# Expert passes of 32 tokens on four column tiles in place of 64 tokens on two, with twins for three of twelve weight buffers

## The chip, the core and the metric

The kernel runs on one core of a Trainium2 chip. Its engines are TensorE (PE, with its weight loads PEld), VectorE (DVE), ScalarE (ACT), GpSimd (POOL) and SyncE (SP); each runs its own queue of instructions in order and waits on semaphores. Transfers between HBM and SBUF are issued from SP, ACT or POOL and run on 16 DMA engines. The metric is device time of one execution in microseconds.

## The reference, cut to what matters

One decoder layer on 320 tokens (a prompt of 256, and 8 sequences of 8 new tokens), D = 1024, all in float32. A token mixer runs first and is not touched. Then comes a mixture of 32 experts, of which each token uses four:

```python
logits = (h @ r_w + r_b).astype(jnp.float32)
top_v, top_i = lax.top_k(logits, TOP_K)                 # 4 of 32
top_w = jax.nn.softmax(top_v, axis=-1)
combine = jnp.sum(one_hot(top_i, N_EXPERTS) * top_w[..., None], axis=-2)
for e in range(N_EXPERTS):
    gu = h @ w_gu[e] + b_gu[e]                          # 1024 -> 2048
    gate = jnp.minimum(gu[..., :D_FF], SWIGLU_LIMIT)
    up = jnp.clip(gu[..., D_FF:], -SWIGLU_LIMIT, SWIGLU_LIMIT)
    act = (up + 1.0) * (gate * jax.nn.sigmoid(SWIGLU_ALPHA * gate))
    out = out + combine[..., e:e + 1] * (act @ w_dn[e] + b_dn[e])   # 1024 -> 1024
```

320 tokens times 4 are 1280 assignments. The reference, evaluated on its own inputs, gives the experts 0 to 31 these numbers of tokens: 25 34 47 33 31 60 29 48 24 29 36 25 46 47 42 48 28 36 30 73 44 39 57 19 21 37 29 40 35 79 71 38.

## The kernel before, in words

**Stages.** The mixer takes the first 425 us or so: the weights of the adaLN modulation, of the input projection and of the output products stream through a ring of twelve buffers of 1 MB (`ring`, `NSLOT` = 12), and SP issues their transfers. Then the router is computed, and a small set of tables says which token sits where in which pass. The experts take the rest.

**A pass.** An expert's tokens are handled in passes of `CAP` = 64 tokens: 35 passes for 32 experts, the loops of PE, ACT and DVE run over passes, and the number of passes is read at run time. One pass on PE is `item` (L849 to L913), with these steps:
1. the bias of gate and up (L859), then the gate/up product (L866): eight blocks of 128 rows, each on one 1 MB buffer, in two column tiles of 64 tokens, so that 64 tokens by 512 columns lie on PSUM partitions 0 to 63 and the next 512 columns on 64 to 127;
2. the gather of the next pass's tokens (L778): a one-hot matrix `Sel` times the tokens;
3. the scatter of the pass before (L797): eight products that put its 64 result rows back on all 320 tokens, which DVE adds into `yacc` (L1505);
4. transposes of the activations (L884) and of the weighted selection (L891);
5. the down product (L900) on four more buffers, with the transposes of the gathered tokens (L785) inside.
DVE clamps and multiplies in between (L1516 to L1523), builds `Sel` (L1491) and `SelW` (L1513), and ACT does the sigmoid (L1087) and copies PSUM to SBUF (L1079 to L1095).

**Weights.** SP issues an expert's twelve transfers in order (`expert`, L417 to L434). Expert e takes buffer s again as soon as the last pass of expert e-1 has used it (`slot_used`, `up_ready`, `dn_ready`). So while an expert has a second pass to come, none of the next expert's transfers is issued.

Of the kernel before, what the change touches and what calls it, by code (L numbers as in the profile page):

```python
# [36 lines left out]
CAP = 64  # L37
# [3 lines left out]
NI = E + MAXEXTRA + 1  # L41
EPS = 1e-6
# [3 lines left out]
NSLOT, SLOT = 12, 2048  # L46
REC_BANKS = (0, 1, 2, 3, 4)
# [5 lines left out]
def _constants():  # L53
# [20 lines left out]
    per = P // E  # L74
    put("thr", (CAP * (i % per + 1))[:, None])
    put("eid", (i // per)[:, None])
    put("pick96", (np.arange(96)[None, :] % E == (i // per)[:, None]).astype(np.float32))
    put("next_eid", (i // per + 1)[:, None])
    put("item_no", np.tile(np.arange(NI), (P, 1)))
    e = np.arange(E)  # L80
    put("e_row", e[None, :])
    put("e_col", e[:, None])
    put("before_e", (i[:, None] < per * e[None, :]).astype(np.float32))
    put("upto_e", (i[:, None] < per * (e[None, :] + 1)).astype(np.float32))
    put("own96", (np.arange(96)[None, :] % E == e[:, None]).astype(np.float32))
# [32 lines left out]
def _turns():  # L118
# [16 lines left out]
    out += list(zip(("count", "place", "posT", "combT", "xitems", "xpos", "xcomb"), "vvvvvvv", (3, 4, 5, 6, 3, 4, 5)))  # L135
# [35 lines left out]
def build(nc, a):  # L171
    ctx = ExitStack()
    with ctx:
# [7 lines left out]
        ring = sb("ring", [P, NSLOT, SLOT])  # L181
        xT = sb("xT", [P, DC, T])
        hT = sb("hT", [P, DC, T])
# [8 lines left out]
        kdtok = sb("kdtok", [P, 3, P])  # L192
        attT = sb("attT", [P, 2, T])
        Sst = sb("Sst", [P, NCH, P])
        S0 = sb("S0", [P, 2, NSEQ, P])
        vblk = sb("vblk", [64, 4, P])
# [4 lines left out]
        itemtab = sb("itemtab", [1, NI + 1 + E], I32)  # L201
        lbt = sb("lbt", [P, 3, H])

# [8 lines left out]
        bdn = S0[0:E, 0, :, :].rearrange("p a b -> p (a b)")  # L212
# [44 lines left out]
        gtok = take(512)  # L257
        h2g = take(DC * CAP)
        gbuf, ubuf, sbuf_, actb, actT, dng = (take(512) for _ in range(6))
        bgu = take(1024).bitcast(BF16)  # L260
        bsel = take(32).bitcast(BF16)
        posI = take(3 * NI).rearrange("p (a i) -> p a i", a=3)
        wI = take(3 * NI).rearrange("p (a i) -> p a i", a=3)
        OHI = take(NI)
        yacc = gates
# [5 lines left out]
        def rtake(n, k=3):  # L271
# [8 lines left out]
        selx = rtake(P)  # L280
        flag, slotq = rtake(1, 1), rtake(1, 1)
        Oq = rtake(NI, 1)
        Oe, starts = rtake(NI, 1), rtake(1, 1)
        posT = small[0:E, 0:T]
        combT = small[0:E, T:2 * T]
        logT = combT
        thrrep = rtake(P, 1)
# [7 lines left out]
        slot_landed = [sem(f"slot_landed{n}") for n in range(NSLOT)]  # L295
        slot_used = sem("slot_used")
# [22 lines left out]
        sel_routed, thr_ready, oq_ready, xoh_ready = (sem("sel_routed"), sem("thr_ready"), sem("oq_ready"),  # L319
                                                                   sem("xoh_ready"))  # L320
# [4 lines left out]
        bsel_ready, gate_ready, up_ready = sem("bsel_ready"), sem("gate_ready"), sem("up_ready")  # L325
# [39 lines left out]

        def pair(n):

            return ring[:, n % NSLOT, :].rearrange("p (k c) -> p k c", k=2)
# [6 lines left out]
        SCATTER = [3, 5, 4, 6, 7, 0, 6, 7]  # L375
# [3 lines left out]
        def _(sp):  # L379
# [36 lines left out]
            def expert(e, i):  # L416

                for s in range(IT_SLOTS):
                    if i is None:
                        wait_slot(NPRE + s)  # L420
                    elif s == 7:
                        sp.wait_ge(up_ready, i + 1)
                    elif s == 11:
                        sp.wait_ge(dn_ready, i + 1)
                    else:
                        sp.wait_ge(slot_used, i * 10 + (USED0 + (s if s < 7 else s - 1) + 1))
                    if s < DC:
                        src = a["exp_w_gu"][0, ds(e, 1), s * P:(s + 1) * P, :].rearrange("a p c -> p (a c)")
                        dst = ring[:, item_slot(s), :]
# [4 lines left out]
                    sp.dma_start(dst, src).then_inc(slot_landed[item_slot(s)], 16)  # L434

            expert(0, None)

            wait_taken(sp, TURN["place"])
            with sp.Fori(1, E) as e:
                expert(e, sp.value_load(itemtab[0:1, ds(e + NI, 1)], min_val=0, max_val=NI - 1))  # L440
# [7 lines left out]
        def _(pool):  # L448
# [43 lines left out]
            pool.dma_start(bdn, a["exp_b_dn"][0, :, :]).then_inc(bdn_landed, 16)  # L492

            pool.wait_ge(merged_done, DC)
            for g in range(3):
                pool.dma_start(bguf[32 * g:32 * g + 32, :], a["exp_b_gu"][0, :, :]).then_inc(bgu_landed, 16)


        @block.tensor
        def _(pe):  # L500
# [262 lines left out]
            for bank in (0, 1, 2):  # L763
                wait_taken(pe, [n for n in range(TURN["count"]) if TURNS[n][2] == bank][-1])
            wait_taken(pe, TURN["tok21"])


            def half(k):

                at = (k % 4) * P + (k // 4) * CAP  # L770
                return slice(at, at + CAP)

            def gather(j):

                pe.wait_ge(sel_ready, j + 1)
                for p in range(3):
                    for h in range(2):
                        last = mm(banks[0][64 * h:64 * h + 64, :], Sel[:, p, :], h2tok[:, p, h * 512:(h + 1) * 512],  # L778
                                  start=(p == 0), stop=(p == 2))
                last.then_inc(gathered, 1)  # L780

            def flip_gathered(j):
                pe.wait_ge(gtok_copied, j + 1)
                for x in range(4):
                    last = nc.tensor.transpose(banks[0][:, x * P:(x + 1) * P], gtok[:, x * P:(x + 1) * P], ident)  # L785
                last.then_inc(gtok_flipped, 1)

            def scatter(i, fills):

                for n in fills:  # L790
                    q, h = n // 2, n % 2
                    if n == 0:
                        pe.wait_ge(dn_copied, i + 1)
                        pe.wait_ge(selw_copied, i + 1)
                    if n >= 6:
                        pe.wait_ge(summed, i * 8 + (n + 6))
                    mm(banks[SCATTER[n]][:, 0:T], dng[64 * h:64 * h + 64, q * P:(q + 1) * P], SelWT[64 * h:64 * h + 64, :],  # L797
                       start=True, stop=True).then_inc(scattered, 1)

            def output_biases(fills):  # L800

                for n in fills:
                    f = 4 * (n % 2) + n // 2
                    if n == 0:
                        pe.wait_ge(bdn_landed, 16)
                    if n >= 6:
                        pe.wait_ge(summed, n - 2)
                    mm(banks[SCATTER[n]][:, 0:T], bdn[:, f * P:(f + 1) * P], combT, start=True, stop=True)\
                        .then_inc(scattered, 1)

            def tables(part):

                X = NI
                if part == "count":
                    b = open_turn("count")
                    for s in range(3):
                        last = mm(b[:, 0:1], selx[:, s, :], ones[:, 0:1], start=(s == 0), stop=(s == 2))
                    last.then_inc(turn_filled, 1)
                elif part == "place":
                    wait_taken(pe, TURN["count"])  # L820
                    b = open_turn("place")
                    mm(b[:, 0:1], C("before"), flag[:, 0, :], start=True, stop=True)
                    mm(b[0:E, 1:2], C("before_e"), flag[:, 0, :], start=True, stop=True)
# [789 lines left out]
```

## Time and profile before

| what | value |
|---|---|
| time, median of 3 runs | 1504.97 us (1500.16 to 1509.39) |
| span of the profiled execution | 1507.8 us |
| PE busy | 1460.0 us, 97% |
| DVE, ACT busy | 441.6 us, 197.3 us |
| moved by DMA | 470.78 MB, mean 312 GB/s |

The profile gives a span for the profiled execution, from its first to its last instruction, and no other time for it; the span lies inside the range of the runs, 2.8 us above their median. PE's busy time counts matmuls that are in flight, so 97% does not say that PE works at its peak.

### The profile page before, as it was taken

What the parts mean: (1) busy time and instruction counts of PE and PEld (TensorE: products, weight loads), DVE (VectorE), ACT (ScalarE), POOL (GpSimd) and SP (SyncE); (2) the same over time, 40 slices, a digit from 0 to 9 for tenths busy, and PEclk for the clock granted to TensorE, in tenths of its full rate; (3) what the DMA queues carried; (4) which work ended last, traced back from release to release, by engine and by line L of the source; (5) the groups of instructions that cost most, each with busy time, mean ns of one, the idle gap of its engine ahead of it and who ended that gap; (6) DMA issues with size and microseconds to landing.
All of it is one profiled execution on the core that took longest, in us unless ns stands there. A gap on an engine that the chain in (4) does not pass through costs nothing.

```text
span 1507.8 us, 18412 instructions
## 1 busy us (share of the span) xinstructions
PE 1460.0 (97%) x6676; PEld 654.1 (43%) x6677; DVE 441.6 (29%) x1096; ACT 197.3 (13%) x334; POOL 21.3 (1%) x35
## 2 busy tenths in 40 slices
PE   5999999999979999999999999999999999999996
PEld 2655566666754333333333333333333333333333
DVE  3133332323373223222322322232232223223226
ACT  2120013000021101111110110111011111111102
POOL 0000000000000000000000000000000000000000
PEclk9999999878998999999999999999999999999998
DMA  9877351104325999999999999997999999996380
GB/s 390 314 286 294 113 181 63 74 12 135 131 112 223 375 417 418 418 417 417 419 418 417 417 419 419 416 417 316 360 418 419 416 418 419 419 416 261 129 332 35
DMA packets 87366, 470.78 MB, mean 312 GB/s; under 512 B 7936, under 2 KB 7952, under 8 KB 51280
## 3 DMA queue, kind: packets, MB, share of 16 engines
q1 hardware_dynamic: 84416, 460.68, 75.5%
q0 software_dynamic: 2352, 7.75, 1.9%
q10 hardware_dynamic: 576, 2.04, 0.3%
q8 instruction: 16, 0.26, 0.1%
q14 instruction: 6, 0.05, 0.0%
HBM read 465.59 MB, written 4.85 MB: 312 GB/s over the span
## 4 chain that ended last, share of the span: by engine, by line
PE 84%; DMA 8%; SPq 5%; DVE 2%; issue 1%; ACT 0%; DVEq 0%
PE bank L866 25%; PE bank L900 14%; PE bank L581 12%; DMA ring<-in_exp_w_gu 7%; PE bank L797 6%; PE bank L778 6%; SPq L434 5%; PE bank L713 3%; PE bank L728 2%; PE bank L579 2%; PE bank L884 1%; PE bank L891 1%; PE bank L664 1%; PE bank L785 1%; PE bank L644 1%; DMA ring<-in_ada_w 1%
## 5 line engine op out<-in xcount | busy, mean ns | idle before, releaser
L866 PE MATMUL bank<-ring,big 128*64 128x512 f32 x2240 | 490.4, 593 | 6.9 <-DMA ring<-in_exp_w_gu 6.9
L866 PEld LDWEIGHTS bank<-ring,big 128*64 128x64 f32 x2240 | 158.2, 137 | 317.6 <-issue 286.2
L900 PE MATMUL bank<-ring,big 128*64 128x512 f32 x1120 | 257.7, 602 | 0.0
L1516 DVE TENSOR_SCALAR big<-bank 128x512 f32<-128x512 f32 x35 | 24.2, 692 | 685.5 <-PE bank L866 685.5
L581 PE MATMUL bank<-hT,ring 128*128 128x320 f32 (+1 forms) x592 | 177.3, 461 | 4.2 <-DVE hT L1161 3.1
L581 PEld LDWEIGHTS bank<-hT,ring 128*128 128x128 f32 (+1 forms) x592 | 117.5, 201 | 69.4 <-issue 27.8
L900 PEld LDWEIGHTS bank<-ring,big 128*64 128x64 f32 x1120 | 74.6, 137 | 129.7 <-issue 127.3
L1505 DVE TENSOR_TENSOR gates<-gates,bank 128x320 f32<-128x320 f32 x272 | 114.2, 481 | 44.5 <-PE bank L797 44.5
L797 PE MATMUL bank<-big 64*128 64x320 f32 x560 | 114.1, 457 | 2.3 <-DVE xT L1559 1.6
L778 PE MATMUL bank<-vtok,big 128*64 128x512 f32 x432 | 100.8, 602 | 0.3 <-DVE big L1446 0.3
L797 PEld LDWEIGHTS bank<-big 64*128 64x128 f32 x560 | 64.0, 185 | 51.5 <-issue 34.9
L1087 ACT ACTIVATE big<-big 128x512 f32<-128x512 f32 x35 | 22.1, 631 | 483.5 <-DVE big L1516 483.5
L778 PEld LDWEIGHTS bank<-vtok,big 128*64 128x64 f32 x432 | 31.3, 139 | 63.0 <-issue 62.5
L1083 ACT ACTIVATE big<-bank 128x512 f32<-128x512 f32 x36 | 21.5, 597 | 193.5 <-PE bank L785 193.5
L713 PE MATMUL bank<-gates,ring 128*128 128x320 f32 x128 | 37.8, 461 | 0.6 <-DVE gates L1356 0.6
L529 PE MATMUL bank<-ring,Sst 128*32 128x512 f32 x192 | 25.5, 672 | 12.4 <-DVE Sst L1122 6.6
L728 PE MATMUL bank<-big,ring 128*128 128x320 f32 x128 | 34.6, 432 | 0.0
L1079 ACT ACTIVATE big<-bank 128x512 f32<-128x512 f32 x36 | 21.5, 597 | 81.1 <-PE bank L778 81.1
L713 PEld LDWEIGHTS bank<-gates,ring 128*128 128x128 f32 x128 | 26.0, 204 | 12.8 <-issue 2.2
L579 PE MATMUL bank<-ring,hT 128*128 128x512 f32 x64 | 29.9, 624 | 0.0
L1513 DVE TENSOR_SCALAR big<-consts,big 128x128 f32<-128x128 f32 x105 | 29.8, 340 | 0.0
L1090 ACT ACTIVATE big<-bank 128x512 f32<-128x512 f32 x35 | 20.9, 597 | 63.7 <-PE bank L884 63.7
(273 smaller groups left out, 846.7 us busy)
## 6 DMA issues: line engine op xcount, KB each, us to landing
ring<-in_exp_w_gu SPq DMA_DIRECT2D x256, 1024.0 KB, 18.1
ring<-in_exp_w_dn SPq DMA_DIRECT2D x128, 1024.0 KB, 16.1
ring<-in_ada_w SPq DMA_DIRECT2D x24, 1024.0 KB, 20.6
ring<-in_w_in SPq DMA_DIRECT2D x20, 1024.0 KB, 9.7
ring<-in_w_out SPq DMA_DIRECT2D x4, 1024.0 KB, 8.5
ring<-in_w_in SPq DMA_DIRECT2D x4, 528.0 KB, 10.4
S<-in_state_hgrn POOLq DMA_DIRECT2D x4, 512.0 KB, 7.5
out_hgrn_sample<-S POOLq DMA_DIRECT2D x4, 512.0 KB, 3.8
```

The source lines that it names most:

```text
L434: sp.dma_start(dst, src).then_inc(slot_landed[item_slot(s)], 16)
L529: last = mm(b[32 * g:32 * g + 32, :], cpad[:, k, :], ring[:, slot[0] % NSLOT, g * 512:(g + 1) * 512], start=(k == 0), stop=(k == DC - 1))
L579: ins = mm(b[0:tn, :], hT[:, k, t0:t0 + tn], wts, start=(k == 0), stop=(k == DC - 1))
L581: ins = mm(b[0:w, 0:T], wts, hT[:, k, :], start=(k == 0), stop=(k == DC - 1))
L713: ins = mm(b[:, 0:T], pair(s0 + k // 2)[:, k % 2, f * P:(f + 1) * P], gates[:, 4 * bi + k, :], start=(k == 0), stop=(k == H - 1))
L728: ins = mm(b[:, 0:T], pair(s0 + k // 2)[:, k % 2, f * P:(f + 1) * P], merged[:, k, :], start=(k == 0), stop=(k == DC - 1))
L778: last = mm(banks[0][64 * h:64 * h + 64, :], Sel[:, p, :], h2tok[:, p, h * 512:(h + 1) * 512], start=(p == 0), stop=(p == 2))
L797: mm(banks[SCATTER[n]][:, 0:T], dng[64 * h:64 * h + 64, q * P:(q + 1) * P], SelWT[64 * h:64 * h + 64, :], start=True, stop=True).then_inc( ...
L866: ins = mm(banks[1 + m][64 * h:64 * h + 64, :], h2g[:, half(k)], ring[:, item_slot(k), c:c + 512], start=False, stop=(k == DC - 1))
L900: ins = mm(banks[4][64 * h:64 * h + 64, :], actT[:, half(k)], pair(item_slot(DC + k // 2))[:, k % 2, h * 512:(h + 1) * 512], start=(k == 0 ...
L1505: TT(yacc[:, f, :], yacc[:, f, :], banks[SCATTER[n]][:, 0:T], ALU.add).then_inc(summed, 1)
L1513: ins = TS(SelW[:, p, :], C("slot_no"), col(posI, p, i), col(wI, p, i), ALU.is_equal, ALU.mult)
```

## The change

`CAP` becomes 32. The four 32-column tiles of PE each take a quarter of the columns: in the gate/up product tile g works on 256 gate columns and 256 up columns, so gate and up share one PSUM bank; gather and down product work on 256 columns a tile; the scatter uses four row tiles of 32 rows. Every expert's tokens are cut into passes of 32, which makes 56 passes of the numbers above: experts 0 to 31 take 1 2 2 2 1 2 1 2 1 1 2 1 2 2 2 2 1 2 1 3 2 2 2 1 1 2 1 2 2 3 3 2. The loops become pairs of experts with an inner loop over passes each. Buffers 0 to 2 of the odd experts go to a second place (`late`, in the room of arrays that the mixer no longer needs), so that the transfers of these three can be issued one expert earlier. The output bias, which had eight products of its own in the first pass, is scattered like the result of a pass that lies ahead of the first one. The tables of the passes are all built before the first pass; before, part of that stood inside it.

```diff
-CAP = 64
+CAP = 32
...
+NAHEAD = 3
+GRP = P // CAP
+HALF = D // GRP
...
+        def item_buffer(s, odd):
+            return late[:, s * SLOT:(s + 1) * SLOT] if odd and s < NAHEAD else ring[:, item_slot(s), :]
...
-        SCATTER = [3, 5, 4, 6, 7, 0, 6, 7]
+        SCATTER = [4, 5, 6, 7, 4, 5, 6, 7]
+        FEATURES = [2 * (n % GRP) + n // GRP for n in range(DC)]
...
+            def expert(e, odd, last1, last2):
 
                 for s in range(IT_SLOTS):
...
+                    ahead = s < NAHEAD
+                    used = last2 if ahead else last1
+                    if used is None:
+                        if last1 is None:
+                            wait_slot(NPRE + s)
                     elif s == 7:
-                        sp.wait_ge(up_ready, i + 1)
+                        sp.wait_ge(gu_ready, used + 1)
...
+            expert(1, True, last_item(0), None)
+            with sp.Fori(1, E // 2) as pairs:
+                e = pairs * 2
+                expert(e, False, last_item(e - 1), last_item(e - 2))
+                expert(e + 1, True, last_item(e), last_item(e - 1))
...
             def scatter(i, fills):
 
                 for n in fills:
...
+                    x, g = n // GRP, n % GRP
+                    if n >= GRP:
+                        pe.wait_ge(summed, i * 8 + (n - GRP + 2))
+                    mm(banks[SCATTER[n]][:, 0:T], dng[part(g), x * P:(x + 1) * P], SelWT[part(g), :],
+                       start=True, stop=True, tile_position=(CAP * g, 0)).then_inc(scattered, 1)
...
                 for k in range(DC):
...
+                    wait_weights(k, pairs, odd)
+                    w = item_buffer(k, odd).rearrange("p (m c) -> p m c", m=2)
+                    for g in range(GRP):
+                        last = mm(out[part(g), :, :], h2g[:, chunk(k)], w[:, :, columns(g)], start=False, stop=(k == DC - 1),
+                                  tile_position=(0, CAP * g))
+                    last.then_inc(gu_ready if k == DC - 1 else slot_used, 1)
                 gather(i + 1)
...
+                pe.wait_ge(dn_copied, i + 1)
+                pe.wait_ge(selw_copied, i + 1)
+                pe.wait_ge(summed, i * 8 + 1)
+                scatter(i, range(GRP))
                 pe.wait_ge(act_ready, i + 1)
...
+                for x in range(2):
+                    last = nc.tensor.transpose(banks[2][:, x * P:(x + 1) * P], actb[:, x * P:(x + 1) * P], ident)
                 last.then_inc(act_flipped, 1)
...
+                flip_gathered(i + 1)
+                scatter(i, range(GRP, 2 * GRP))
                 pe.wait_ge(act_copied, i + 1)
                 for k in range(DC):
...
+                    for g in range(GRP):
+                        last = mm(banks[2][part(g), HALF:2 * HALF], actT[:, chunk(k)],
+                                  pair(item_slot(DC + k // 2))[:, k % 2, columns(g)],
+                                  start=(k == 0), stop=(k == DC - 1), tile_position=(0, CAP * g))
...
+                flip_weights(i + 1)
...
+            def item(i):
                 dve.wait_ge(gathered, i + 1)
                 select(i + 1)
...
+                dve.wait_ge(gu_ready, i + 1)
+                TS(gbuf, banks[1][:, 0:HALF], LIMIT, None, ALU.min).then_inc(gate_clamped, 1)
+                step(TS(ubuf, banks[1][:, HALF:2 * HALF], -LIMIT, LIMIT, ALU.max, ALU.min))
+                step(STT(ubuf, ubuf, 1.0, gbuf, ALU.add, ALU.mult))
+                dve.wait_ge(swish_ready, i + 1)
+                TT(actb, ubuf, sbuf_, ALU.mult).then_inc(act_ready, 1)
                 for p in range(3):
                     ins = TS(SelW[:, p, :], C("slot_no"), col(posI, p, i), col(wI, p, i), ALU.is_equal, ALU.mult)
                 ins.then_inc(selw_ready, 1)
```

PE's queue in one pass, between the gate/up product and the down product. Before (`big` holds the small operands, `vtok` the tokens; L778 gather, L797 scatter, L884, L891 and L785 transposes, L900 down product):

```order
L778 MATMUL bank<-vtok,big 64x512 [waits sel_ready]
L778 MATMUL bank<-vtok,big 64x512 x5
L797 MATMUL bank<-big 128x320 [waits selw_copied,dn_copied]
L797 MATMUL bank<-big 128x320 x4
L884 MATMUL bank<-consts,big 128x128 [waits summed]
L884 MATMUL bank<-consts,big 128x128 x3
L797 MATMUL bank<-big 128x320 [waits gtok_copied]
L797 MATMUL bank<-big 128x320 [waits summed]
...
L900 MATMUL bank<-ring,big 64x512 [waits slot_landed4,summed]
```

The same place now (L802 gather, L818 scatter, L858 and L809 transposes, L867 down product):

```order
L802 MATMUL bank<-vtok,big 32x256 [waits sel_ready]
L802 MATMUL bank<-vtok,big 32x256 x11
...
L818 MATMUL bank<-big 128x320 [waits summed]
L818 MATMUL bank<-big 128x320 x3
L858 MATMUL bank<-consts,big 128x128 [waits act_ready]
L858 MATMUL bank<-consts,big 128x128
L809 MATMUL bank<-consts,big 128x128 [waits gtok_copied]
L809 MATMUL bank<-consts,big 128x128
L818 MATMUL bank<-big 128x320 [waits summed]
...
L867 MATMUL bank<-ring,big 32x256 [waits slot_landed4,act_copied]
```

Four scatter products instead of five stand ahead of the activations' transposes, and the other four, each with its own wait on DVE's sums, stand behind all transposes and right ahead of the down product.

DVE's queue in one pass. Before (L1513 builds `SelW`, L1516 to L1523 work on the gate/up result, L1505 adds the scatter results):

```order
L1513 TENSOR_SCALAR big<-consts,big 128x128
L1516 TENSOR_SCALAR big<-bank 128x512 [waits gate_ready]
L1520 TENSOR_SCALAR big<-bank 128x512 [waits act_ready,up_ready]
L1521 SCALAR_TENSOR_TENSOR big<-big 128x512 [waits vector_step]
L1523 TENSOR_TENSOR big<-big 128x512 [waits swish_ready,vector_step]
L1496 TENSOR_SCALAR big<-ones,big 96x64
L1505 TENSOR_TENSOR gates<-gates,bank 128x320 [waits scattered]
```

Now (L1512 to L1516, L1518 `SelW`, L1501 the selection of the bias, L1506 the sums):

```order
L1512 TENSOR_SCALAR big<-bank 128x256 [waits gu_ready]
L1513 TENSOR_SCALAR big<-bank 128x256
L1514 SCALAR_TENSOR_TENSOR big<-big 128x256 [waits vector_step]
L1516 TENSOR_TENSOR big<-big 128x256 [waits swish_ready,vector_step]
L1518 TENSOR_SCALAR big<-consts,big 128x128
L1501 TENSOR_SCALAR big<-ones,big 96x32
L1506 TENSOR_TENSOR gates<-gates,bank 128x320 [waits scattered]
```

The three instructions that build `SelW` have moved from ahead of the gate/up result to between the activations and the sums.

## Rows read from the trace of the kernel before

**Rows 1.** The page: busy time of the engines; one group that runs once per pass.
```profile
PE 1460.0 (97%) x6676; PEld 654.1 (43%) x6677; DVE 441.6 (29%) x1096; ACT 197.3 (13%) x334; POOL 21.3 (1%) x35
...
L1516 DVE TENSOR_SCALAR big<-bank 128x512 f32<-128x512 f32 x35 | 24.2, 692 | 685.5 <-PE bank L866 685.5
```

**Rows 2.** Chain in order of time, expert passes: start us, us, what.
```profile
832.57 24.77 DMA ring<-in_exp_w_gu
...
892.81 24.78 DMA ring<-in_exp_w_gu
...
1055.08 13.73 PE bank L866 x64
...
1083.85 13.73 PE bank L866 x64
...
1478.50 5.30 PE bank L900 x24
```

**Rows 3.** Busy time by stretch: PE, PEld, DVE, ACT, POOL, PEclk, DMA share, GB/s.
```profile
502.00:812.00 310.00, 310.00 (x1498) 116.18 (x1495) 83.03 (x209) 36.82 (x64) 0.00 (x0) 1.00 1.02 418
812.00:1046.00 234.00, 227.13 (x1085) 82.57 (x1082) 58.06 (x144) 27.21 (x47) 0.00 (x0) 1.00 1.02 417
```

**Rows 4.** Timeline of one pass: start us, us, engine line op out<-in xcount [idle before].
```profile
613.06 13.90 PE L866 MATMUL bank<-ring,big 128*64 128x512 f32 x64
...
626.80 2.74 PE L778 MATMUL bank<-vtok,big 128*64 128x512 f32 x12
...
627.02 0.69 DVE L1520 TENSOR_SCALAR big<-bank 128x512 f32<-128x512 f32 x1 [0.17 <-PE bank L866]
...
629.08 0.24 DVE L1496 TENSOR_SCALAR big<-ones,big 96x64 bf16<-96x64 f32 x1
...
629.47 1.88 PE L797 MATMUL bank<-big 64*128 64x320 f32 x10
...
630.31 2.08 DVE L1505 TENSOR_TENSOR gates<-gates,bank 128x320 f32<-128x320 f32 x5 [0.99 <-PE bank L797]
...
631.28 0.65 PE L884 MATMUL bank<-consts,big 128*128 128x128 f32 x4
...
631.87 1.38 PE L797 MATMUL bank<-big 64*128 64x320 f32 x6
...
633.75 5.37 PE L900 MATMUL bank<-ring,big 128*64 128x512 f32 x24
...
634.40 0.85 DVE L1513 TENSOR_SCALAR big<-consts,big 128x128 f32<-128x128 f32 x3
...
641.40 0.60 PE L859 MATMUL bank<-big 96*64 96x512 bf16 x4
...
641.84 1.46 PE L866 MATMUL bank<-ring,big 128*64 128x512 f32 x6
```

**Rows 5.** Chain, 70 to 100 us: four column tiles (128*32), two tiles with 256 columns.
```profile
71.06 7.00 PE bank L529 x64
...
91.99 3.60 PE bank L575 x32
```

**Rows 6.** Groups of DVE: a 256-wide form; the clearing form nearest to the new one.
```profile
L1310 DVE TENSOR_TENSOR attT<-bank,consts 128x256 f32<-128x256 f32 x8 | 3.4, 422 | 33.9 <-PE bank L633 33.9
...
L1119 DVE MEMSET vtok<- 64x1024 f32 x1 | 0.9, 912 | 0.3 <-DVE Sst L1118 0.3
```

**Rows 7.** DMA issues in 463 to 464 us, queue idle before: KB each, us to landing.
```profile
ring<-in_exp_w_gu SPq DMA_DIRECT2D x1, 1024.0 KB, 5.3
```

**Rows 8.** Timeline, start of the kernel and of the passes; columns as in rows 4.
```profile
18.25 1.93 PE L529 MATMUL bank<-ring,Sst 128*32 128x512 f32 x8 [0.70 <-DMA ring<-in_ada_w]
...
460.68 0.62 PE L859 MATMUL bank<-big 96*64 96x512 bf16 x4
...
487.90 7.34 PE L900 MATMUL bank<-ring,big 128*64 128x512 f32 x24
```

**Rows 9.** Busy time by stretch around 487 us; columns as in rows 3.
```profile
488.00:492.00 4.00, 4.00 (x10) 1.14 (x12) 1.35 (x6) 0.44 (x1) 0.00 (x0) 0.51 0.01 4
```

More of the change, by code:

```diff
@@ L279, in build @@
         ngt = rtake(1)
[L280 to L283, printed above, removed]
+        over = rtake(NTHR, 1)
+        nitems, bounds = rtake(1, 1), rtake(2, 1)
         posT = small[0:E, 0:T]
-        combT = small[0:E, T:2 * T]
-        logT = combT
-        thrrep = rtake(P, 1)
+        logT = small[0:E, T:2 * T]
+        startrep = rtake(P, 1)
         frow = rtake(NI, 1)
@@ L295, in build @@
         slot_landed = [sem(f"slot_landed{n}") for n in range(NSLOT)]
+        late_landed = [sem(f"late_landed{n}") for n in range(NAHEAD)]
         slot_used = sem("slot_used")
@@ L776, in gather @@
                 for p in range(3):
-                    for h in range(2):
-                        last = mm(banks[0][64 * h:64 * h + 64, :], Sel[:, p, :], h2tok[:, p, h * 512:(h + 1) * 512],
-                                  start=(p == 0), stop=(p == 2))
+                    for g in range(GRP):
+                        last = mm(banks[0][part(g), 0:HALF], Sel[:, p, :], h2tok[:, p, columns(g)],
+                                  start=(p == 0), stop=(p == 2), tile_position=(0, CAP * g))
                 last.then_inc(gathered, 1)
@@ L874, in item @@
-                if first:
-                    wait_all_turns()
-                else:
-                    pe.wait_ge(summed, i * 8)
+                out = banks[1][:, :].rearrange("p (m c) -> p m c", m=2)
+                bias = bgu.rearrange("p (m c) -> p m c", m=2)
+                for g in range(GRP):
+                    mm(out[part(g), :, :], bsel[0:96, :], bias[0:96, :, columns(g)], start=True, stop=False,
+                       tile_position=(0, CAP * g))
+                for k in range(DC):
+                    wait_weights(k, pairs, odd)
+                    w = item_buffer(k, odd).rearrange("p (m c) -> p m c", m=2)
+                    for g in range(GRP):
+                        last = mm(out[part(g), :, :], h2g[:, chunk(k)], w[:, :, columns(g)], start=False, stop=(k == DC - 1),
+                                  tile_position=(0, CAP * g))
+                    last.then_inc(gu_ready if k == DC - 1 else slot_used, 1)
@@ L913, in _ @@
[L913 to L922 removed]
+                        wait_weights(DC + k // 2, pairs, odd)
@@ new lines, in _ @@
+            for s in range(3):
+                last = mm(b[0:E, 0:1], sel[:, s, :], ones[:, 0:1], start=(s == 0), stop=(s == 2))
+            last.then_inc(turn_filled, 1)
+            wait_taken(pe, TURN["tok21"])
+            gather(0)
+            pe.wait_ge(nitems_ready, 1)
+            b = open_turn("place")
+            mm(b[0:96, 0:1], C("before96", E), nitems[0:E, 0, :], start=True, stop=True)
+            mm(b[0:96, 1:2], C("upto96", E), nitems[0:E, 0, :], start=True, stop=True)
+            mm(b[0:1, 2:2 + E], nitems[0:E, 0, :], C("before96", E)[:, 0:E], start=True, stop=True)
@@ L923, in _ @@
+            count = first_item(E)
+            pe.wait_ge(dn_copied, count + 1)
+            pe.wait_ge(selw_copied, count + 1)
+            pe.wait_ge(summed, count * 8 + 1)
             pe.wait_ge(h2g_copied, count + 1)
-            scatter(count - 1, range(8))
+            scatter(count, range(8))
             for n in range(8):
                 pe.wait_ge(x3sq_ready, n + 1)
-                last = mm(banks[1][:, 0:T], ones[:, :], hT[:, 4 * (n % 2) + n // 2, :], start=(n == 0), stop=(n == 7))
+                last = mm(banks[1][:, 0:T], ones[:, :], hT[:, FEATURES[n], :], start=(n == 0), stop=(n == 7))
```

361 lines of the change are left out of this document (141 added, 220 removed).

## The prediction, on record before the result

> **What bounds the kernel now.** I read the page first: PE is busy 97% of the span and DVE 29%, and a group that runs once per pass counts 35 [rows 1]; the 32 experts' tokens cut into 64s give 35 passes too, so the counts told above are those of the run. Then the chain of waits in order of time. It shows two regimes. From the second pass to 812 us and again behind expert 19, the gate/up products follow each other every 28.77 us (1055.08 to 1083.85) and PE alone sets the pace. Between, the chain waits 24.8 us at a time on weight transfers, and 60.24 us (832.57 to 892.81) hold two experts: 30.12 us for 12 MB, 2.51 us a buffer [rows 2]. The stretches show that the transfers run at 417 to 418 GB/s in both regimes, with PE at its full clock [rows 3]: a pass of 28.77 us lies just under what the transfers take, the experts with two passes build up a lead, and the others use it up. The kernel stands 1.35 us per expert from its transfers; only the passes beyond the first of experts 19, 29 and 30 are plain loss.
>
> So the question for the change is: with 56 passes, how long is a pass, and how well do passes and transfers fill each other?
>
> **A pass, step by step.** The products first. Four column tiles appear in the adaLN products: 64 matmuls with 512 columns in 7.00 us [rows 5], so the gate/up product, with the same count and width, takes **7.00** in place of 13.74 (613.06 to 626.80, [rows 4]).
> The Trainium skill, page "TensorE: Matmul & The Clock Gate", Part 3 on packing small matmuls, measured 3.07 times for four tiles and not 4; by that figure the product would take an estimated 8.9 us, a pass some 2.8 us more, and the sum some 84 us more. The adaLN row disagrees, 7.00, and I follow it.
> Gather and down product have 256 columns. Two tiles at that width did 32 matmuls in 3.60 us, 16 rounds of 0.225 [rows 5]; no row has four tiles at 256. Four abreast give 6 rounds, 1.35, for the gather and 16 rounds, **3.60**, for the down product; no better than two abreast gives 2.70 and 7.20, and nothing less than the first is possible at this width. I take the first, since four tiles do run abreast at 512.
>
> Between gate/up and down lies a chain that used to be covered. DVE starts 0.22 us after the product (626.80 to 627.02, [rows 4]). Its four instructions on the gate/up result are now 256 wide, 0.42 each [rows 6], together 1.7: the activations are there at 1.9 us. Now the moved `SelW`, 0.85 for three, then the bias selection, 0.24, and the first sum, 0.48, less some 0.2 of overlap between neighbours: the first sum stands at 3.25. The next three follow at 0.416 (2.08 for five): 4.5 [rows 4]. The last four scatter products each wait for one of these sums, and the down product is queued behind the last of them; it needs 0.64 for its two matmuls and 0.1 until the tiles change: **5.25**. PE's own work in this time (gather 1.35, scatter 1.4, transposes 0.5, changes of tiling 0.4) is 3.7 and is covered. Before, the sums belonged to a scatter whose first five products needed no sum, and PE idled only some tenths.
> The rest of a pass: three transposes of `SelW`, under the 0.59 of the four at 631.28, and the bias on four tiles, half of its 0.44 (641.40 to 641.84), with their changes: 0.9 [rows 4]. The sum is 7.00 + 5.25 + 3.60 + 0.9, about **16.8 us**; two passes take 33.6, which is over the transfers' 30.1.
>
> **How passes and transfers meet.** Expert e+1's buffers 3 to 11 can be asked for only as the last pass of e uses them, the first of them 3.8 us into that pass; SP waits there, and the three for e+2 stand behind. The twins give 3 buffers, 7.5 us, of lead, no more.
> - Two-pass experts in a row: 33.6 each; PE bounds, and the transfers pause.
> - A one-pass expert: PE is through in 16.8, the transfers need 30.1. The next expert's first pass then waits for its buffers. From the release of buffer 3 in the pass ahead: twelve buffers, 30.1, nine more, 22.6, 2.8 until the last is signalled (5.3 less 2.5, [rows 7]), its matmuls 0.9, transposes and bias 0.9, and 3.5 to the same point in the following pass: 61 us for the two, twice the transfers and about one. A second one-pass expert between adds 30.1.
> By the sequence told above there are six such pairs, (4,5) (6,7) (11,12) (16,17) (18,19) (26,27), and two triples, (8,9,10) (23,24,25): 6 × 61 + 2 × 91 = **548**. The remaining 30 passes (experts 0, 1 to 3, 13 to 15, 20 to 22, 28 to 31, the third of 19) go at PE's pace: 30 × 16.8 = **504**.
>
> **Start and end.** The first pass began at 460.68 [rows 8]. The tables now stand ahead of it, with a clearing of 2560 columns on DVE (0.9 for 1024, [rows 6]), against a shorter gather: I take **463**, bounds 460.7 and 468. Earlier transfers of the twins gain nothing, because expert 1's first pass needs nothing that is late. From the end of the last down product (1478.50 plus the 7.65 of 633.75 to 641.40, [rows 2, 4]) to the end of the span are 21.7, and the end works the same way.
> The clock: adaLN matmuls that came in bursts behind transfers ran 8 in 1.93 us, half the rate of the 64 in 7.00 [rows 5, 8]; the first pass after thin work will start so (2.5), and so will the passes that wait for transfers. There half the rate is still faster than a buffer, 1.75 against 2.51; only the end of the pass and the start of the next pay, 0 to 4 a group; I take 1, so 8 in all. PE reads three loop bounds per pair of experts; bounds 0 and 8, I take 2, since the one load per pass before leaves no gap.
>
> Sum: 463 + 504 + 548 + 21.7 + 2.5 + 8 + 2 = **1549** against the span of 1507.8. The span shown lies 2.8 above the median, so I forecast **1546 us**, 41 more. The weights are still loaded once and the gate/up work is halved per pass, but the time between products is paid 56 times. One microsecond of a pass is worth 30 us.
>
> **Rivals.**
> 1. *The sums stay covered* (not slower). If DVE's chain were done by the time PE gets there, the stretch would be PE's own 3.7 and a pass 15.3: 1546 - 45 = about 1501. For it: DVE's instructions are shorter than before and it is busy under half of a pass. Against: seven instructions and four sums stand in order in its queue, each with a duration from a row. It decides at a stretch of 3.9 us, where the time equals today's. 12%.
> 2. *The clock falls in the thin stretch of PE-paced passes.* In the first pass of the kernel before, thin scatter work with 32 rows was followed by a granted clock of 0.51, and 24 down matmuls took 7.34 in place of 5.37 [rows 4, 8, 9]. For it: the new stretch has 5.25 us with little on PE. Against: about 7 us of such steps per pass never cost the clock from 502 us on [rows 3]. A fall costs 2 to 4 us; in a third to all of the 30 passes 1566 to 1660, most likely about 1585. 20%.
> The Trainium skill, page "TensorE: Matmul & The Clock Gate", in its section on how the clock's oscillation bites in real kernels, says that waits for transfers between bursts bring the low clock back each time; by it the ten passes that wait would lose up to 4 us each, an estimated 30 more in all than I take.
> 3. *Four tiles at 256 columns run no better than two*: 3.6 more in the down product, while the longer gather is mostly covered; 30 × 3.6, some 1655. 6%.
> That the change makes another number of passes than 56 I leave out: the same counts give 35 before.
>
> **How the numbers follow.** My case has 62%; with its own bounds (p from 16.3 to 17.5, start, clock) it spans 1520 to 1580. The first rival's 12% lie half under 1490 and half within 1% (about what a measurement of this kernel can tell from no change), and 3% of my own case reach into that band. Faster 0.05, same 0.09, slower 0.86. The range leaves out most of rival 1 and the upper part of 2 and all of 3: 1510 to 1605.
>
> **What would show it.** In the trace after: the gate/up product's 64 matmuls in 7.0; the down product's in 3.6; between them 5.25, with the last scatter products waiting for DVE's sums; the six passes of experts 1 to 3 in 101 us; 61 us for experts 4 and 5, with PE waiting for transfers in 5's first pass; transfers under 418 GB/s wherever two-pass experts follow each other. I am wrong if the stretch between the products is under 3.9 us, if the transfers run through without a pause, or if the granted clock is at 0.5 in passes that wait for nothing.

## The result, and the profile after

| | median us | lowest to highest |
|---|---|---|
| before | 1506.32 | 1500.16 to 1509.39 |
| changed | 1542.76 | 1540.70 to 1652.62 |

The changed kernel takes 1.0244 times as long, 95% interval 1.0215 to 1.0274: 36 us more, where 41 were forecast. One of its four executions took 1652.62 at a mean granted clock of 0.817, where the other three had 0.932 to 0.938; it is left out of the ratio, and it has no trace. The profiled execution has a span of 1540.7 us.

The page of the changed kernel, the rows that answer to [rows 1]: busy time of the engines, and a group that runs once per pass.

```profile
PE 1397.3 (91%) x11837; PEld 668.9 (43%) x11838; DVE 523.0 (34%) x1490; ACT 275.0 (18%) x517; POOL 22.8 (1%) x38
...
L1512 DVE TENSOR_SCALAR big<-bank 128x256 f32<-128x256 f32 x56 | 23.8, 425 | 705.3 <-PE bank L848 705.3
```

56 passes, and a PE that is no longer busy all the time. The chain of waits in order of time (start us, us, what), answering to [rows 2]; L848 is the gate/up product, L867 the down product:

```profile
479.31 6.92 PE bank L848 x64
491.29 3.59 PE bank L867 x64
495.78 6.92 PE bank L848 x64
507.75 5.28 PE bank L867 x64
...
589.50 23.75 DMA ring<-in_exp_w_gu
...
661.48 23.07 DMA ring<-in_exp_w_dn
...
1001.13 6.92 PE bank L848 x64
```

A pass takes 16.47 us (479.31 to 495.78). From one gate/up product to the next it comes out the same to 0.02 us in 27 of 55 cases. The others, behind the first pass, have one or more of three additions: a wait for transfers, in ten passes (nine of them show as 22 to 25 us of DMA in the chain); 1.27 us more between two pairs of experts; and a down product of 5.28 in place of 3.59, which is the clock.

Busy time by stretch, columns as in [rows 3] (PE, PEld, DVE, ACT, POOL, PEclk, DMA share, GB/s):

```profile
461.50:577.00 115.50, 110.70 (x1190) 47.19 (x1186) 42.36 (x130) 22.85 (x46) 0.00 (x0) 0.98 0.88 356
577.00:656.60 79.60, 69.23 (x712) 28.58 (x704) 24.00 (x75) 14.26 (x28) 0.00 (x0) 0.94 1.01 413
...
1073.00:1195.00 122.00, 116.23 (x1322) 51.09 (x1319) 45.08 (x141) 24.95 (x49) 0.00 (x0) 1.00 0.85 344
```

Here both halves of the loss stand side by side. Where two-pass experts follow each other PE sets the pace and the transfers pause (356 and 344 GB/s). Where a one-pass expert comes, the transfers run at their full 413 and PE is idle for 10 us in 80. In the kernel before, they ran at 417 to 418 in both regimes. Neither engine is full now; each waits for the other in turn.

One pass (timeline; columns as in [rows 4]; L842 bias, L802 gather, L818 scatter, L858 and L809 transposes):

```profile
527.14 3.66 PE L867 MATMUL bank<-ring,big 128*32 128x256 f32 x64
530.73 0.64 PE L824 MATMUL bank<-consts,big 128*128 128x128 f32 x3
531.30 0.40 PE L842 MATMUL bank<-big 96*32 96x512 bf16 x4
531.53 7.04 PE L848 MATMUL bank<-ring,big 128*32 128x512 f32 x64
538.40 1.47 PE L802 MATMUL bank<-vtok,big 128*32 128x256 f32 x24
538.65 0.42 DVE L1512 TENSOR_SCALAR big<-bank 128x256 f32<-128x256 f32 x1 [10.26 <-PE bank L848]
...
539.80 0.82 PE L818 MATMUL bank<-big 32*128 32x320 f32 x8
539.90 0.42 DVE L1516 TENSOR_TENSOR big<-big 128x256 f32<-128x256 f32 x1
540.24 0.85 DVE L1518 TENSOR_SCALAR big<-consts,big 128x128 f32<-128x128 f32 x3
540.55 0.44 PE L858 MATMUL bank<-consts,big 128*128 128x128 f32 x2
541.01 0.23 DVE L1501 TENSOR_SCALAR big<-ones,big 96x32 bf16<-96x32 f32 x1
541.16 3.26 DVE L1506 TENSOR_TENSOR gates<-gates,bank 128x320 f32<-128x320 f32 x8
541.69 2.00 PE L818 MATMUL bank<-big 32*128 32x320 f32 x8 [0.48 <-DVE gates L1506]
...
543.61 1.72 PE L867 MATMUL bank<-ring,big 128*32 128x256 f32 x28
```

The second scatter takes 2.00 us where the first takes 0.82 with as many matmuls: its four products wait for one sum each, and the sums stand behind `SelW` on DVE. From the end of the gate/up product (531.53 + 7.04 = 538.57) to the down product (543.61) are 5.04 us. The down product runs four tiles abreast at 256 columns (3.66 for 64 matmuls, in the first row, which is that of the pass ahead), the gate/up product at 512 (7.04 for 64).

### The profile page after: what moved, and what is told of

Same layout as the page of the kernel before. It is cut to its first block, busy times and chain, and to the rows that moved or that the text cites. A ratio compares the mean times of both kernels' runs of the same rounds, so it can differ in the third digit from the quotient of the medians.

```text
span 1540.7 us, 30155 instructions
## 1 busy us (share of the span) xinstructions
PE 1397.3 (91%) x11837; PEld 668.9 (43%) x11838; DVE 523.0 (34%) x1490; ACT 275.0 (18%) x517; POOL 22.8 (1%) x38
## 4 chain that ended last, share of the span: by engine, by line
PE 70%; DMA 15%; DVE 8%; issue 4%; SPq 2%; DVEq 1%; ACT 0%
PE bank L848 21%; PE bank L867 12%; PE bank L600 11%; DMA ring<-in_exp_w_gu 8%; PE bank L818 7%; DMA ring<-in_exp_w_dn 6%; PE bank L732 2%; PE bank L747 2%; SPq L442 2%; PE bank L598 2%; PE bank L824 2%; DVE gates L1506 1%; DVE big L1514 1%; DVE big L1518 1%; DVE big L1513 1%
## 5 line engine op out<-in xcount | busy, mean ns | idle before, releaser
L848 PE MATMUL bank<-ring,big 128*32 128x512 f32 x2840 | 351.0, 633 | 49.1 <-DMA ring<-in_exp_w_gu 48.8
L1512 DVE TENSOR_SCALAR big<-bank 128x256 f32<-128x256 f32 x56 | 23.8, 425 | 705.3 <-PE bank L848 705.3
L867 PE MATMUL bank<-ring,big 128*32 128x256 f32 x3584 | 221.8, 401 | 3.8 <-DMA ring<-in_exp_w_dn 3.8
L848 PEld LDWEIGHTS bank<-ring,big 128*32 128x32 f32 x2840 | 84.5, 113 | 287.2 <-issue 169.4
L818 PE MATMUL bank<-big 32*128 32x320 f32 x912 | 161.9, 481 | 26.6 <-DVE gates L1506 25.0
L1506 DVE TENSOR_TENSOR gates<-gates,bank 128x320 f32<-128x320 f32 x448 | 182.7, 477 | 1.5 <-PE bank L818 1.5
L600 PE MATMUL bank<-late,ring 128*128 128x320 f32 (+1 forms) x592 | 177.4, 461 | 3.9 <-DVE late L1166 3.1
L867 PEld LDWEIGHTS bank<-ring,big 128*32 128x32 f32 x3584 | 115.6, 115 | 107.5 <-issue 39.8
L600 PEld LDWEIGHTS bank<-late,ring 128*128 128x128 f32 (+1 forms) x592 | 117.3, 201 | 68.8 <-issue 27.5
L818 PEld LDWEIGHTS bank<-big 32*128 32x128 f32 x912 | 84.9, 183 | 82.6 <-DVE gates L1506 38.3
L848 PE MATMUL bank<-late,big 128*32 128x512 f32 x744 | 87.0, 598 | 3.9 <-DMA late<-in_exp_w_gu 3.9
L802 PE MATMUL bank<-vtok,big 128*32 128x256 f32 x1368 | 88.5, 395 | 1.4 <-DVE big L1451 1.4
L802 PEld LDWEIGHTS bank<-vtok,big 128*32 128x32 f32 x1368 | 44.3, 115 | 64.3 <-issue 44.9
L1518 DVE TENSOR_SCALAR big<-consts,big 128x128 f32<-128x128 f32 x168 | 47.8, 341 | 0.1
L842 PE MATMUL bank<-big 96*32 96x512 bf16 x224 | 22.6, 392 | 22.2 <-issue 22.2
L848 PEld LDWEIGHTS bank<-late,big 128*32 128x32 f32 x744 | 22.0, 109 | 46.5 <-issue 36.0
## 6 DMA issues: line engine op xcount, KB each, us to landing
ring<-in_exp_w_dn SPq DMA_DIRECT2D x128, 1024.0 KB, 11.2
```

Of the source, the lines that this page charges most:

```text
L600: ins = mm(b[0:w, 0:T], wts, hT[:, k, :], start=(k == 0), stop=(k == DC - 1))
L802: last = mm(banks[0][part(g), 0:HALF], Sel[:, p, :], h2tok[:, p, columns(g)], start=(p == 0), stop=(p == 2), tile_position=(0, CAP * g))
L818: mm(banks[SCATTER[n]][:, 0:T], dng[part(g), x * P:(x + 1) * P], SelWT[part(g), :], start=True, stop=True, tile_position=(CAP * g, 0)).the ...
L848: last = mm(out[part(g), :, :], h2g[:, chunk(k)], w[:, :, columns(g)], start=False, stop=(k == DC - 1), tile_position=(0, CAP * g))
L867: last = mm(banks[2][part(g), HALF:2 * HALF], actT[:, chunk(k)], pair(item_slot(DC + k // 2))[:, k % 2, columns(g)], start=(k == 0), stop= ...
L1506: TT(yacc[:, f, :], yacc[:, f, :], banks[SCATTER[n]][:, 0:T], ALU.add).then_inc(summed, 1)
```

## The experiments

Times given as measured are medians. To see where each microsecond went I cut every trace at the starts of its gate/up products, into four parts: up to the first; the 30 passes that PE paces (experts 0 to 3, 13 to 15, the third of 19, 20 to 22, 28 to 31); the six pairs and two triples in which one-pass experts make PE wait (26 passes, "eight places"); and what follows the last down product.

| profiled execution | up to first | 30 passes | eight places | behind | span |
|---|---|---|---|---|---|
| forecast | 463 | 507.5 | 557 | 21.7 | 1549 |
| changed kernel | 461.3 | 510.5 | 545.8 | 23.1 | 1540.7 |
| e1_late_selw | 463.0 | 489.6 | 545.8 | 22.9 | 1521.5 |
| e2_half_after | 456.9 | 511.4 | 441.7 | 22.9 | 1432.9 |
| e4_no_twins | 461.3 | 535.1 | 582.7 | 22.8 | 1601.8 |
| e5_banks | 461.3 | 473.1 | 549.6 | 22.8 | 1506.8 |
| e6_banks_twin4 | 459.7 | 466.7 | 538.4 | 23.2 | 1487.9 |
| e7_selw_twice | 461.0 | 548.7 | 564.2 | 21.8 | 1595.7 |
| e8_twin4 | 459.5 | 513.3 | 539.5 | 22.7 | 1534.9 |
| e9_one_load | 459.7 | 457.9 | 541.0 | 21.7 | 1480.3 |
| e10_half_best | 463.4 | 467.7 | 407.1 | 22.9 | 1361.1 |

(507.5 is 504 with the forecast's 2.5 for the clock of the first pass and half of its 2 for the loop bounds; 557 is 548 with its 8 for the clock in the places that wait and the other half.)

**The time between the products: e1_late_selw.**

```diff
+                add_scattered(i)
                 for p in range(3):
                     ins = TS(SelW[:, p, :], ...)
                 ins.then_inc(selw_ready, 1)
                 select_bias(i + 1)
-                add_scattered(i)
```

> The three instructions that build SelW (0.85 us) and the one of the bias selection (0.23) stand behind the eight sums on DVE instead of ahead of them; nothing else is changed. My theory: the stretch between the gate/up and the down product ends with DVE's queue (the four instructions on the gate/up result, SelW, the selection, four sums), so it shrinks from 5.04 to about 3.96 us, a PE-paced pass from 16.47 to 15.4, and some 30 such passes take 32 us less: about 1511. The passes that wait for transfers stay (62 us for experts 4 and 5 together). Rival: the stretch is PE's own work (gather, eight scatter products, four transposes, changes of tiling), and DVE only happens to end last; then the order on DVE changes nothing and the time stays within 3 us of 1543.

Measured 1521.70, ratio to before 1.0091 (1.0061 to 1.0121): 21 us less than the changed kernel, so the stretch is held by DVE, but not to the extent forecast. It shrank to 4.53 and not to 3.96. The timeline of one pass:

```profile
539.01 0.82 PE L818 MATMUL bank<-big 32*128 32x320 f32 x8
539.11 0.42 DVE L1516 TENSOR_TENSOR big<-big 128x256 f32<-128x256 f32 x1
539.76 0.44 PE L858 MATMUL bank<-consts,big 128*128 128x128 f32 x2
539.85 3.27 DVE L1506 TENSOR_TENSOR gates<-gates,bank 128x320 f32<-128x320 f32 x8 [0.31 <-PE bank L818]
...
540.39 1.99 PE L818 MATMUL bank<-big 32*128 32x320 f32 x8
```

The bracket in the row of the sums tells why: DVE is now early and waits 0.31 us for PE's first scatter products, which stand behind the gather. Taking 1.08 us out of one queue gave 0.51, the rest went to the other queue. The 30 passes fell by 20.8: 15.3 for the stretch, the rest because no pass behind the first that waits for nothing lost its clock. The eight places took 545.8 both times: there a shorter pass is worth nothing.

**The opposite: e7_selw_twice.**

```diff
+                for p in range(3):
+                    ins = TS(SelW2[:, p, :], C("slot_no"), col(posI, p, i), col(wI, p, i), ALU.is_equal, ALU.mult)
                 for p in range(3):
                     ins = TS(SelW[:, p, :], C("slot_no"), col(posI, p, i), col(wI, p, i), ALU.is_equal, ALU.mult)
```

> The changed kernel with the three instructions of SelW issued twice, the first time into a place that is not read: 0.85 us more on DVE ahead of the sums. My theory: a PE-paced pass grows by 0.85 to 17.3, 30 times: 25 us; and the granted clock, which fell in the stretch in 9 of the passes that wait for nothing, falls in more of them, at 1.7 us each: 1570 to 1605. Rival: DVE's queue is not what the down product waits for: 1543 within 3.

Measured 1591.06, ratio 1.0562 (1.0514 to 1.0611). The stretch is 5.81, and PE's idle time ahead of the second scatter (timeline) grew from 0.48 to 1.24:

```profile
534.88 1.99 PE L819 MATMUL bank<-big 32*128 32x320 f32 x8 [1.24 <-DVE gates L1507]
```

The two profiled executions lie 55 us apart (the medians 48). The 30 passes take 38 of it: 23 are 30 times 0.77, the other 15 the clock. The remaining 18 lie in the eight places, where pace, clock and transfers mix, and are not taken apart. In the changed kernel, of the 45 passes behind the first that wait for no transfer, 8 (not 9, as the expectation has it) have a down product of 5.3; here 19 of 45 have one of 4.9 or more, two of which follow in the chain:

```profile
495.98 6.00 PE bank L868 x64
...
516.26 6.11 PE bank L868 x64
```

**The transfers: e2_half_after and e3_half_before.**

```diff
+                    cut_to = 1 if isinstance(e, int) else 2
                     if s < DC:
-                        src = a["exp_w_gu"][0, ds(e, 1), s * P:(s + 1) * P, :]...
-                        dst = item_buffer(s, odd)
+                        w = SLOT // cut_to
+                        src = a["exp_w_gu"][0, ds(e, 1), s * P:(s + 1) * P, 0:w]...
+                        dst = item_buffer(s, odd)[:, 0:w]
```

The down weights are cut alike, and the kernel before in the same way.

> Only half of each weight buffer is transferred from expert 2 on (the gate/up and down results of these experts are therefore not the reference's); all instructions of the engines stay. My theory: in the passes that wait, the transfers' rate is the limit; at half the bytes every pass is PE's: 461 + 56 x 16.47 + 16 x 1.27 for the turns of the loop over pairs + some 15 for the clock + 22.4 behind the last product, about 1441, 100 us less. Rival: what delays the transfers is that buffers are released late (SP's waits, the receipt of a transfer), not their rate; then the passes that wait lose only part of the 12 to 15 us each, and the time stays over 1490.

> The kernel before with only half of each weight buffer transferred from expert 1 on (results not the reference's). My theory: PE sets its pace, and only the eight passes of 29.6 to 30.1 us shorten to 28.77: 10 us less, about 1496. Rival: its transfers hold it as much as the changed kernel's; then 40 us less or more, under 1470.

Measured 1438.57, ratio to the whole kernel before 0.9553 (0.9522 to 0.9583); and 1495.35, ratio 0.9926 (0.9900 to 0.9953). The chain of e2_half_after in what were the passes of experts 5 and 6:

```profile
597.18 6.92 PE bank L851 x64
...
613.65 6.92 PE bank L851 x64
...
631.40 6.91 PE bank L851 x64
```

and busy time by stretch, the same one as above, with no DMA left in the chain:

```profile
577.00:656.60 79.60, 75.27 (x851) 32.19 (x839) 26.30 (x81) 17.16 (x33) 0.00 (x0) 1.00 0.80 280
```

The table says it best: the 30 passes took 511.4 against 510.5, the eight places 441.7 against 545.8. The wait is the transfers' rate, all 104 us of it. The pair of runs turns the result over: with halved transfers on both sides the changed kernel is 57 us faster than the one before, with the whole ones 36 slower. The kernel before loses only 11 us to its transfers, since it overlaps them nearly throughout.

**The twins: e4_no_twins and e8_twin4.** `NAHEAD = 0`, and `NAHEAD = 4` with the fourth twin in room freed in `big`:

```diff
-        bdn = take(HALF)
+        bdn = osq[:, 0:HALF]
+        off[0] = 2848
         bsel = take(CAP // 2).bitcast(BF16)
...
+            if odd and s == 3:
+                return cut(6 * HT - SLOT, SLOT)
             return late[:, s * SLOT:(s + 1) * SLOT] if odd and s < NAHEAD else ring[:, item_slot(s), :]
```

> The changed kernel without twins: every buffer is asked for again only when the expert ahead has used it. My theory: three buffers less of lead, 7.5 us, in each of the eight places where a one-pass expert makes PE wait for transfers: 60 us more, about 1603. Rival: the transfers are behind anyway wherever PE waits, and the twins only move the wait; then 1543 within 5.

> The changed kernel with a fourth twin (buffer 3), nothing else. My theory: a two-pass expert takes PE 33 us and the transfers 30.1, so only 2.8 us of lead come in per two-pass expert, and where one-pass experts follow each other closely the fourth buffer of lead is seldom filled: about 1537, 5 less. Rival: every twin is worth what the first three are, 62 us together by e4_no_twins, about 20 each: 1522.

Measured 1605.28, ratio 1.0654 (1.0619 to 1.0689), and 1538.80, ratio 1.0236 (1.0212 to 1.0261). Both times were met, but the first not quite for its reason: only 37 of the 62 us lie in the eight places, 25 in the 30 passes. Without twins the first pass of the other experts can wait as well, for its last gate/up buffer, its last down buffer or both: 16 passes that wait for nothing with the twins wait here, and PE idles for 16.6 us in such waits within the 30 passes. The clock is not the reason: a longer down product without a wait stands in five passes here, in eight with the twins. The timeline of such a pass, in e4_no_twins:

```profile
886.99 1.06 PE L848 MATMUL bank<-ring,big 128*32 128x512 f32 x8 [0.72 <-DMA ring<-in_exp_w_gu]
...
897.23 1.07 PE L867 MATMUL bank<-ring,big 128*32 128x256 f32 x16 [1.34 <-DMA ring<-in_exp_w_dn]
```

So three twins are worth 62 us and a fourth 4. A buffer of lead pays only where there is lead to fill it.

**Both sides together: e5_banks, e6_banks_twin4, e9_one_load.** e5_banks adds to e1_late_selw two PSUM banks that lie idle at that moment:

```diff
-        SCATTER = [4, 5, 6, 7, 4, 5, 6, 7]
+        SCATTER = [4, 5, 6, 7, 3, 1, 4, 5]
...
-                    if n >= GRP:
-                        pe.wait_ge(summed, i * 8 + (n - GRP + 2))
+                    if n >= 6:
+                        pe.wait_ge(summed, i * 8 + (n - 6 + 2))
...
+                pe.wait_ge(summed, i * 8 + 7)
                 flip_weights(i + 1)
```

> e1_late_selw, and the second four scatter products go to banks 3, 1, 4 and 5 instead of 4 to 7: only the last two still wait, for the first and second sum. My theory: with SelW gone from the queue the stretch (4.53 us) is held by the sums that the last scatter products wait for; with two of the four waits gone it takes about 3.8 and a PE-paced pass 15.2, just over the transfers' 30.1 for two, and the clock stays up in every pass that waits for nothing. The 30 such passes give some 20 us, of which the transfers take part back: about 1506. Rival: the changes of tiling and the transposes hold the stretch at 4.5; then 1521 as before.

> e5_banks with a fourth twin (buffer 3). My theory: once a two-pass expert takes PE no longer than its transfers take, PE waits for transfers, and each further buffer of lead is worth up to 2.5 us in each of the eight places: about 1490, faster than the kernel before by 1%. Rival: a fourth twin brings nothing, since no lead can be built up at a pace that equals that of the transfers: 1506 as e5_banks.

Measured 1504.73, ratio 1.0004 (0.9987 to 1.0021): the whole loss is gone. And 1492.75, ratio 0.9930 (0.9905 to 0.9954). The timeline of e6_banks_twin4: the second scatter takes 1.24 in place of 2.00, and no idle time stands in its row; the stretch is 3.74 and the pass 15.16.

```profile
507.94 7.05 PE L851 MATMUL bank<-ring,big 128*32 128x512 f32 x64
...
517.56 1.24 PE L821 MATMUL bank<-big 32*128 32x320 f32 x8
...
518.73 3.66 PE L870 MATMUL bank<-ring,big 128*32 128x256 f32 x64
```

The fourth twin, worth 4 us to the changed kernel, is worth 12 to this one (1504.73 to 1492.75): two passes now take PE 30.3 us, about what the transfers take, so they run on through the two-pass experts. Busy time by stretch, the first three experts and a waiting stretch:

```profile
461.00:577.00 116.00, 112.89 (x1313) 46.75 (x1309) 43.63 (x133) 24.96 (x49) 0.00 (x0) 1.00 0.97 395
...
640.00:800.00 160.00, 130.74 (x1349) 47.52 (x1350) 47.16 (x146) 27.06 (x52) 0.00 (x0) 0.90 1.02 418
```

In e5_banks one of the 30 passes has a down product of 7.31 and several have one of 3.9 to 4.1, in place of 3.66. These are waits: with three twins the product runs into a down buffer that has not landed. Two of them:

```profile
494.08 1.68 PE L867 MATMUL bank<-ring,big 128*32 128x256 f32 x16 [2.39 <-DMA ring<-in_exp_w_dn]
...
558.26 1.07 PE L867 MATMUL bank<-ring,big 128*32 128x256 f32 x16 [0.16 <-DMA ring<-in_exp_w_dn]
```

The granted clock around the second stays at 1.00; behind the first, the longest of these waits, it falls:

```profile
492.00:496.00 4.00, 1.92 (x18) 0.79 (x18) 0.00 (x0) 0.20 (x1) 0.00 (x0) 0.80 1.01 418
555.00:559.00 4.00, 3.84 (x66) 1.87 (x64) 3.26 (x12) 0.00 (x0) 0.00 (x0) 1.00 1.04 422
```

All passes of e5_banks behind the first that wait for nothing have a down product of 3.66, so the expectation on the clock held. In e6_banks_twin4 these waits are gone, at the same stretch: of the 18.9 us between the two profiled executions (the medians differ by 12), 6.4 lie in the 30 passes and 11.2 in the eight places.

Then the turn of the loop over pairs. In the changed kernel PE reads three loop bounds there (timeline: the last transposes, the bias of the next pass):

```profile
580.15 0.64 PE L824 MATMUL bank<-consts,big 128*128 128x128 f32 x3
582.04 0.40 PE L842 MATMUL bank<-big 96*32 96x512 bf16 x4 [1.26 <-issue]
```

e9_one_load packs the three into one number:

```diff
-                n0, n1, n2 = first_item(e), first_item(e + 1), first_item(e + 2)
+                packed = pe.value_load(pairtab[0:1, ds(pairs, 1)], min_val=0, max_val=128 * 128 * 128 - 1)
+                n0, n1, n2 = packed // 16384, (packed // 128) % 128, packed % 128
```

> e6_banks_twin4, and PE reads one packed number per pair of experts in place of three loop bounds. My theory: the turn of the outer loop, 2.33 us from the end of the down product to the next gate/up product where 0.73 is usual, is three loads of 0.7 us in a row on PE's sequencer, partly behind the last transposes; with one load it takes about 1.3. Of 16 turns some eight lie in stretches that PE paces: 8 us less, about 1485. Rival: the turn is the branch and the code behind it, not the loads; then the turn stays at 2.3 and the time at 1493.

Measured 1482.04, ratio 0.9834 (0.9810 to 0.9857): the fastest version here, 1.7% under the kernel before. The turn in the timeline of e6_banks_twin4, and in its own:

```profile
507.73 0.40 PE L845 MATMUL bank<-big 96*32 96x512 bf16 x4 [1.56 <-issue]
```

```profile
506.48 0.64 PE L829 MATMUL bank<-consts,big 128*128 128x128 f32 x3
507.28 0.40 PE L847 MATMUL bank<-big 96*32 96x512 bf16 x4 [0.16 <-issue]
```

0.16 us of idle time is left where e6_banks_twin4 had 1.56. The loads were the cost, not the branch; it came out lower than expected (0.9 from product to product, not 1.3). Its gain lies in the 30 passes (466.7 to 457.9), none of it in the eight places.

**What is left: e10_half_best**, with the cut of e2_half_after in e6_banks_twin4.

> e6_banks_twin4 with half of each weight buffer transferred from expert 2 on (results not the reference's). My theory: without the transfers it runs at PE's pace: 461 + 56 x 15.16 + 16 x 1.6 + some 4 for the clock + 22.4 behind the last product, about 1362, 130 us less; so the transfers hold this version more than they hold the changed kernel (104 us). Rival: the time between products has been shortened for nothing, since PE now waits elsewhere: over 1400.

One execution: 1362.94. So the transfers hold this version by 130 us, and the 30 passes are as in e6_banks_twin4 (467.7 and 466.7). What remains lies in the waiting places, which 407 us of PE's work would fill and which take 538. By this a pass that is made shorter still would help only in the 30; no run shows that. I did not try more lead than four buffers; no room was left.

## Why the prediction was right, point by point

- **The gate/up product at 7.0**: 7.04. The row of adaLN held. The factor of 3.07 that the Trainium skill gives for four row tiles (page "TensorE: Matmul & The Clock Gate", Part 3 on packing small matmuls) would have made it an estimated 8.9; the trace of the change does not bear it out for these column tiles.
- **The down product at 3.6**: 3.66. Rival 3 is out.
- **The stretch at 5.25**: 5.04, with the waits where they were expected, on DVE's sums. e1_late_selw and e7_selw_twice show that DVE's queue sets it. The stretch that rival 1 needed, 3.9 to equal the time of before, was not there; e5_banks reaches 3.74, close to the 3.7 that the prediction gave to PE's own work, and its time equals that of before.
- **A pass at 16.8**: 16.47; 30 of them 10 us less than the 504.
- **Pairs at 61 and triples at 91**: 57.8 to 62.6, and 89.7 and 93.9; together 545.8 against 548, or 557 with the terms for clock and loop that the prediction adds for these places. The forecast for these places was 11 us too high in all. e2_half_after shows that it is the rate of the transfers.
- **Start and end**: 461.3 against 463, 23.1 against 21.7.
- **The loop bounds were mis-sized.** "PE reads three loop bounds per pair of experts; bounds 0 and 8, I take 2, since the one load per pass before leaves no gap." They leave 1.26 us of idle time at each of the 15 turns between two pairs, 19 us in all: 9 us, at seven turns, in the 30 passes, the others inside the eight places. One load hides behind the transposes, three do not.
- **The clock.** I took 10.5 for the first pass and the waiting places. In the 30 passes it took 1.4 in the first and four times 1.69. This is the mechanism of rival 2 at a small size: 5.28 us for a down product, as in the fourth row of the chain of the changed kernel. A low clock in passes that wait for nothing was named as a sign of being wrong, and it came, in 8 of 45; the main case did not have it. (By rival 2's own terms, 30 falls of 4 us, its upper end is 1666 and not 1660; a fall cost 1.69.) Two stretches of the pass in that row, with the granted clock as the last figure but two:

```profile
503.00:507.00 4.00, 3.52 (x39) 1.92 (x31) 3.93 (x13) 1.46 (x4) 0.00 (x0) 1.00 0.99 418
507.00:512.00 5.00, 5.00 (x55) 2.54 (x56) 1.94 (x7) 0.00 (x0) 0.00 (x0) 0.66 1.01 426
```

The second is the down product: part of it runs at the lower of the two levels, 1.2 GHz, right behind the thin stretch. Between transfers the clock falls too (0.94 in the waiting stretch shown), but in these places the transfers end last, and they took 11 us less than forecast; the 30 us more that I worked out beside it, from what the Trainium skill says on the clock's oscillation (page "TensorE: Matmul & The Clock Gate", the section on how it bites in real kernels), did not come.

The four differences of the table, -1.7, +3.0, -11.2 and +1.4, make up the 8.5 us between 1549.2, the unrounded sum, and the 1540.7 measured. That it came out so close is in part luck. In the 30 passes a pass forecast too long (10 us) hid the loop bounds (8 us more than their share of the 2) and the clock (6 more than the 2.5) that were forecast too small; the six passes of experts 1 to 3, named as a sign at 101 us, took 103.1.

## What to carry to other kernels

Halving a product's time does not halve a pass: look for the chain of small steps that it used to cover, and count how often it will be paid. When an engine's pace lies close to that of the transfers everywhere, making it faster for some experts and slower for others is worth only as much lead as there are buffers to store it. And the worth of a buffer of lead depends on the pass: the fourth was worth 4 us at a pass of 16.47 and 12 at one of 15.16, so judge it again once the pass has been shortened.

## What the runs showed of the hardware that I had not expected

- Three loads of a register from SBUF in a row stopped PE for 1.26 us in the changed kernel and for 1.56 in e6_banks_twin4; one in their place, with the arithmetic to unpack it, for 0.16 in e9_one_load.
- Whether the clock falls in passes that wait for nothing is not a matter of the stretch's length alone. Behind the first pass it fell in none at 4.53 us (e1_late_selw) and in none at 3.74 (e5_banks, e6_banks_twin4), in 8 of 45 at 5.04 and in 19 of 45 at 5.81. What picks out the 8 among passes with the same stretch stays open.
